# When the last output weight is loaded, and where y's last parts stand ahead of its casts and splits

## The edit

Both loads of `last_raw` wait for the turning of pair 3's last blocks (`J3`) on TensorE. Before, the first waited for the last scores and the second also for `weigh(1)`. The load of `x_res`, behind them in the queue, no longer has that wait of its own. On ScalarE the casts of WO1's first two pairs move behind the turned gate's copy and the casts of y's parts 1 and 2. On VectorE the splits of these pairs move behind the making of those parts and their splits. TensorE's list stays as it is.

```diff
@@ load_out, SyncE
                 else:
-                    sp.wait_ge(s_S, unit_no(3, 1))
-                    if half:
-                        sp.wait_ge(s_O, 1)
+                    sp.wait_ge(s_T, turned_no("J3"))
                     sp.dma_start(last_raw[:, ks, :], w_out[:, ks, HALF:DM]).then_inc(s_last[half], 16)
@@ SyncE
             load_out(1, 0)
             load_out(1, 1)
-            sp.wait_ge(s_T, turned_no("J3"))
             sp.dma_start(x_res[:, :, :], x_tok.rearrange("p (b c) -> p b c", b=2)).then_inc(s_res, 16)
@@ ScalarE
             store_y_hi(0)
-            split_hi("WO1", range(2))
             store_gate_T(1)
             store_y_hi(1)
             store_y_hi(2)
-            split_hi("WO1", range(2, 4))
+            split_hi("WO1", range(4))
@@ VectorE
             store_y_lo(0)
-            split_lo("WO1", range(2))
             weighed_b(1)
             weighed_b(2)
             store_y_lo(1)
             store_y_lo(2)
-            split_lo("WO1", range(2, 4))
+            split_lo("WO1", range(4))
```

## The computation

```python
def reference(x, norm_gain, w_in, b_forget, q_norm_a, k_norm_a, q_norm_b, k_norm_b,
              sinks, rel_bias_table, w_out):
    for layer in range(DEPTH):
        h = rms_norm(x, norm_gain[layer]).astype(x.dtype)
        proj = jnp.einsum('bsd,de->bse', h, w_in[layer])
        qa, ka, va, ga, qb, kb, vb, gb, fb = jnp.split(proj, SPLITS, axis=-1)
        ...
        ya = window_attention(qa, ka, va, sinks[layer], rel_bias_table)
        ...
        yb = forgetting_attention(qb, kb, vb, log_f)
        y = jnp.concatenate([ya * jax.nn.silu(ga.astype(jnp.float32)),
                             yb * jax.nn.silu(gb.astype(jnp.float32))], axis=-1).astype(x.dtype)
        x = x + jnp.einsum('bse,ed->bsd', y, w_out[layer])
    return x
```

## Where the time went without the edit

| what | value |
|---|---|
| time, median of 2 runs | 185.38 us (185.34 to 185.42) |
| the profiled execution's own time | 185.85 us |
| its span on core 3, the slowest | 184.0 us (the cores: 182.5 to 184.0) |
| TensorE busy with matmuls | 178.6 us, 97% of the span |
| VectorE busy | 121.1 us, 66% |
| ScalarE busy | 95.5 us, 52% |
| hardware DMA queue, share of 16 engines | 61.2% |
| loads of `last_raw`, 1024 KB each | 2, median 9.3 us from issue to landing |

### One profiled run, no edit

One profiled execution on the slowest core, in us unless ns is written; L12 is line 12 of the kernel. 1 busy time (PEld: TensorE's weight loads), 2 busy tenths in 40 slices (PEclk: granted clock), 3 DMA queues, 4 the chain that ended last, 5 costly groups with the idle time before them and its releaser, 6 DMA issues.

```text
span 184.0 us, 3055 instructions; the slowest of 8 cores (182.5 to 184.0 us)
## 1 busy us (share of the span) xinstructions
PE 178.6 (97%) x1175; PEld 154.3 (84%) x1175; DVE 121.1 (66%) x208; ACT 95.5 (52%) x169; POOL 44.0 (24%) x37
## 2 busy tenths in 40 slices
PE   7699999999999999999999999999999999999994
PEld 7599999999999898878888677868476688898893
DVE  0476756899796983978627682965599574079341
ACT  4499959300875539535716375764613752095400
POOL 4910000299000007019009028900600000000000
PEclk9998888888888888888888888888888888888899
DMA  6998989920052092074272988898888889704611
GB/s 158 231 294 265 249 299 334 322 82 0 7 156 72 28 338 93 12 260 192 110 232 30 241 213 215 196 369 187 195 246 261 180 180 291 286 7 90 255 57 57
DMA packets 16766, 33.55 MB, mean 182 GB/s; under 512 B 1416, under 2 KB 9072, under 8 KB 15472
## 3 DMA queue, kind: packets, MB, share of 16 engines
q1 hardware_dynamic: 16752, 33.36, 61.2%
HBM read 29.91 MB, written 3.45 MB: 181 GB/s over the span
## 4 chain that ended last, share of the span: by engine, by line
PE 95%; DMA 3%; ACT 0%; DVE 0%; SPq 0%; issue 0%
PE ps L1242 28%; PE ps L1176 17%; PE ps L1177 16%; PE ps L1178 16%; PE ps L1172 5%; PE ps L1308 4%; PE ps L1378 4%; DMA kf_raw<-w_kf_in 3%; PE ps L1405 2%; PE ps L1339 1%; PE ps L1350 1%; ACT kf_hi L570 0%; PE ps L1418 0%; DVE o_sb L1167 0%; PE ps L1424 0%; SPq L412 0%
## 5 line engine op out<-in xcount | busy, mean ns | idle before, releaser
L884 DVE TENSOR_TENSOR w_lo<-w_raw,w_hi 128x1024 fp32r<-128x1024 f32 (+1 forms) x28 | 35.1, 1278 | 5.9 <-ACT w_hi L604 5.8
L1242 PE MATMUL ps<-kf_hi,hT_hi 128*128 128x256 f32 (+1 forms) x128 | 36.4, 302 | 1.8 <-ACT kf_hi L570 1.8
L1242 PE MATMUL ps<-kf_hi,hT_lo 128*128 128x256 f32 (+1 forms) x128 | 36.3, 301 | 0.0
L1242 PE MATMUL ps<-kf_lo,hT_hi 128*128 128x256 f32 (+1 forms) x128 | 36.3, 301 | 0.0
L604 ACT CAST w_hi<-w_raw 128x1024 fp32r<-128x1024 f32 (+1 forms) x28 | 26.8, 982 | 12.5 <-DVE x_sq L878 7.2
L1176 PE MATMUL ps<-w_hi,hT_hi 128*128 128x512 f32 x64 | 28.7, 448 | 0.0
L1242 PEld LDWEIGHTS ps<-kf_hi,hT_hi 128*128 128x128 f32 x128 | 26.5, 214 | 2.0 <-ACT kf_hi L570 2.0
L1177 PE MATMUL ps<-w_lo,hT_hi 128*128 128x512 f32 x64 | 27.7, 433 | 0.0
L1178 PE MATMUL ps<-w_hi,hT_lo 128*128 128x512 f32 x64 | 27.7, 433 | 0.0
L1242 PEld LDWEIGHTS ps<-kf_lo,hT_hi 128*128 128x128 f32 x128 | 26.5, 214 | 0.0
L1242 PEld LDWEIGHTS ps<-kf_hi,hT_lo 128*128 128x128 f32 x128 | 26.4, 214 | 0.0
(11 more groups left out here) (172 smaller groups left out, 309.3 us busy)
## 6 DMA issues: line engine op xcount, KB each, us to landing
w_raw<-w_main_in SPq DMA_DIRECT2D x10, 1024.0 KB, 6.6
xs<-xT_in SPq DMA_DIRECT2D x15, 256.0 KB, 7.4
turned_probs<-blocks_b SPq DMA_DIRECT2D x12, 192.0 KB, 3.5
kf_raw<-w_kf_in SPq DMA_DIRECT2D x8, 260.0 KB, 8.2
spare_lo<-c_rows_dram SPq DMA_DIRECT2D x8, 256.0 KB, 6.0
w_raw<-w_out_in SPq DMA_DIRECT2D x2, 1024.0 KB, 8.4
last_raw<-w_out_in SPq DMA_DIRECT2D x2, 1024.0 KB, 9.3
spare_lo<-turned_probs SPq DMA_DIRECT2D x3, 512.0 KB, 7.2
```

Of the source, the lines that this page charges most:

```text
L884: nc.vector.tensor_tensor(w_lo[s][:, ks, 0:c], raw_of(chunk)[:, ks, 0:c], f32(w_hi[s][:, ks, 0:c]), ALU.subtract).then_inc(s_wlo, 1)
L1242: mm = nc.tensor.matmul(dst, (hT_hi, hT_hi, hT_lo)[term][:, t, k, :], (kf_hi, kf_lo, kf_hi)[term][:, k, cols_k], start=(k == 0 and term == ...
```

## Expected

TensorE was taken to bound the kernel, busy up to its last matmul. With nothing added to its path and nothing taken off, the sum was 0 us, 185.4; it predicted 185.35 us, range 184.8 to 186.0.

## On the chip

Change in run time: +2.8%.

The changed kernel takes 190.38 us (median of 11 runs), the kernel before 185.53 us (10 runs). The ratio is 1.0283, with a 95% interval from 1.0254 to 1.0312: slower, by 4.9 us. Every ratio compares only executions in which neither half of the chip was slowed, so it is not exactly the quotient of the two medians. The profiled execution took 190.96 us, and its slowest core, core 5, spans 189.0 us where core 3 of the kernel before spanned 184.0.

What follows compares the result with a forecast made beforehand.

Steps and rivals of the forecast that it cites:

- the time moves only if an operand of TensorE comes late, or if the clock changes: Where the change acts: TensorE is busy 7.00 of 7.00 us, then 6.30 of 6.30 and 6.09 of 6.10; its list stays.
- Nothing is added to the path: Last weight's loads, casts and splits: every pair ready 3 us or more before TensorE wants it; the sum is 0 us.
- The landing times: Last weight's halves land near 168.5 and 171.3 us, x_res near 172.5, with 2.5 MB in the queue.
- The way to slower that was named, 190.0 us: Halves share the queue at 150 GB/s, landing about 177.7; TensorE stands 4.6 us; chance 0.02 of slower by over 2%.
- The faster case that was named, a clock that rises sooner: First-weight matmuls: clock rises at 169.1 instead of 175.3, 1.2 us less, 184.2 us; no chance of its own given.
- harmless, as predicted: New order on ScalarE and VectorE: y's parts up to 0.5 us sooner, splits still 3 us or more early; no gain.

## Looking back

### Why the prediction was wrong

The forecast was no change, 185.35 us; the kernel takes 190.38. The cause is the supply of instructions. TensorE's program comes to the core in transfers of 16 KB over the same DMA engines as the data, nine of them in both kernels. One falls in the weighing of group B (the short products of the probabilities with the values). In the kernel before it went alone, between the two halves of the last weight, at 163.9 us. The change sends both halves and the residual input, 2.5 MB, off at 161.5 us, and the transfer of instructions starts only when 1.2 to 1.4 MB of them are through, at 165.7 to 169.3 us by core. TensorE runs out of instructions in the middle of the last pair's weighing. It stands for 0.6 to 3.3 us, and on the slowest core for 3.1 us.

The Trainium skill, "Runtime: NRT & Kernel Launch", section "Instruction fetch mechanics", says that each engine's sequencer fetches its instructions over a DMA queue of its own, in blocks of 16 KiB or 256 instructions. The trace agrees: packets of 16 KB on a queue of their own, a tenth packet when 176 instructions were added, and a place of the stop that moved by 28 instructions when 28 were added. The same section of the Trainium skill says that the cost of a block boundary is mostly hidden; here it was not, with 3.1 us open. The Trainium skill, "DMA: Bandwidth & Descriptors", section "Queues, rings and completion order", says that a DMA engine takes turns between queues only at whole packets of up to 64 descriptors. By that rule a small transfer can have to wait for more of a large one than its own size. The packet that waited for over 1 MB is compatible with it, though no run here changed the shape of the loads' descriptors.

Point by point:

- TensorE is busy up to its last matmul, so "the time moves only if an operand of TensorE comes late, or if the clock changes". This is the step that failed. It left out that TensorE also needs its own instructions. No operand was late: the idle time of 3.08 us was ended by "issue", with the next matmul waiting for nothing. The runs that show it were made on a chip that grants the clock in full. With nothing added to the changed kernel but 176 waits on semaphores already met, ahead of that place in TensorE's list, the transfer came before the loads were issued, no core stood in the weighing, and the kernel took 165.60 us. The changed kernel took 171.18 us on the same chip, and the kernel before 167.77. With 28 such waits the stop came 28 instructions sooner in the work.
- "Nothing is added to the path": the loads were thought harmless since their data has time. It had: with the stop gone and the loads at the same time (the run with 176 waits more), three cores waited for a weight's splits, 0.5 us at most. What they pushed aside was never in the sum.
- The landing times were some 1.4 to 2.2 us too early: predicted near 168.5, 171.3 and 172.5 us for the two halves and x_res; 8.4 and 11.5 us after their issue the halves landed at about 169.9 and 173.4 on core 5, and x_res 12.2 us after its own at 174.7. This did not decide anything: the four casts then ran from 173.28 without a pause.
- The way to slower that was named, 190.0 us, is near the measured 190.38, but by another mechanism: late splits of the first pair. In the trace no product waited for that pair. The agreement is chance.
- The faster case that was named, a clock that rises sooner, did not come; the opposite did. Towards the end of the stop the granted clock fell to 0.50, the lower of the two levels, 1.2 GHz. The products against the first weight start 0.43 us apart on the slowest core, twelve of them, and 0.26 us apart in the kernel before. The Trainium skill, "TensorE: Matmul & The Clock Gate", section "What's actually happening", says that the array's clock goes to half after idling; the trace agrees. It fell on the five cores that stood 2.2 to 3.3 us, and not on the three that stood 0.6 to 1.4 us. The length of the stop does not settle it alone: in the run with only the second half and x_res held back, on a chip with the full clock, one core stood 2.0 us and its clock fell (0.61 in the mean of the four us behind), and another stood 2.2 us and kept it (1.00).
- The kernel with the new order of y's parts and the old loads took 0.994 of the kernel before, on a chip with the full clock: harmless, as predicted. Five of its cores stood for 0.8 to 1.0 us, from the same cause, since at that clock the first half was still under way when the instructions were needed.

The sum, slowest core against slowest core: the first product against the output weight starts at 172.41 us and not at 169.10, 3.3 us later. From there to the start of the last addition it is 14.05 us (172.41 to 186.46) and not 12.33 (169.10 to 181.43), 1.7 us more by the low clock, net of a higher one after it. Together 5.0 us, the difference of the spans, 189.0 and 184.0; the medians differ by 4.9 us.

What stays open: why three of the cores moved their loads faster at the start and so lost little, whether smaller pieces of the load would let the instructions through, and whether the cures work as well at the clock of 0.81, at which the loss of 4.9 us was measured. None of this was tried.

### What to carry to other kernels

An engine that is busy without a pause still has one supplier that no semaphore shows, its instruction stream. Before loads are bunched, look for the instruction packets in the DMA view, and keep a burst such as these 2.5 MB from going out just ahead of one while the engine issues many short instructions. An estimate of how long a block lasts, with the 256 instructions that the Trainium skill gives it ("Runtime: NRT & Kernel Launch", section "Instruction fetch mechanics"): some 5 us at the 55 per us of the weighing, against 28 us at the 9 per us (57 in 6.30 us) of the 512-column products. A stop that the profile puts down to "issue", at the same instruction on every core, is the sign. A stop of TensorE can cost a second time in its clock: here 3.1 us of stop went with 5.0 us more of span on the slowest core, 1.7 us of them by the clock.

### What the runs showed of the hardware

- The transfer of 16 KB takes 0.9 to 1.3 us once it starts, and TensorE goes on 2.2 to 2.9 us after its start on the eight cores of the changed kernel (169.3 to 171.68 us on core 5).
- Parting the loads by 3 us did not let it through: with the second half and x_res held back that long, TensorE still stopped for 2.6 us on the slowest core, and the kernel took 1.016 of the one before. With both halves held back by 3 us the packet went first and no core stopped in the weighing, but TensorE waited up to 2.5 us for the last weight, and the kernel took 1.009 of the one before.
- Waits on semaphores long met cost nothing measurable on TensorE among 512-column matmuls: with 176 of them added the kernel was the fastest of all that ran there, 0.989 of the kernel before. One reading, not shown by a run, is that the kernel before loses a little to the same cause at a clock of 1.00, as the kernel with its loads and the new order did on five cores.
